# A trunk layer on eight cores: order of the first step, the post-norm folded with the modulation, doubled value tiles, states ahead of up

## The chip, the cores and the metric

The kernel runs as one program on all 8 cores of one Trainium2 chip (two dies, cores 0 to 3 and 4 to 7). The cores do not talk to each other. The time is the device time of the slowest core in microseconds; each profile is one execution, and its rows are those of one core.

## The reference, cut to what matters

One layer of a hybrid backbone in float32 for 128 context tokens and 1024 latent tokens, width 1024:

```python
h   = rms_norm(x, n1_pre) * (1 + sc1) + sh1        # mod = silu(cond) @ ada_w + ada_b, split in six
q, k, v, g_ret, u_a, u_b, gate_ret, gate_conv = split(h @ w_in)
o   = bidirectional_retention(rope(q) * dk**-0.5, rope(k), v)   # 4 heads of 256, cached states; returns final states
ret_out  = (silu(g_ret) * head_group_norm(o, gn_w)) @ ret_w_out
conv_out = silu(layer_norm(depthwise_conv31(u_a * sigmoid(u_b)))) @ conv_w_out
mixed = sigmoid(gate_ret) * ret_out + sigmoid(gate_conv) * conv_out
x   = x + g1 * rms_norm(mixed @ w_mix_out, n1_post)             # the post-norm
h2  = rms_norm(x, n2_pre) * (1 + sc2) + sh2
a, gl = split(depthwise_conv3(h2 @ ffn_w_up))                   # 2 x 2816
x   = x + g2 * rms_norm((silu(a) * gl) @ ffn_w_down, n2_post)
```

## The kernel before

Seven cores own 147 latent tokens each, core 7 the 128 context tokens. Every core reads the whole sequence (x_seq, 8 tiles of 128 rows) for keys and values, and its own rows with a halo (x_own, 180 rows) for the rest. From the first norm on, tiles are transposed: features on the 128 partitions, tokens along the free axis, so the own part is 8 tiles of 128x150 to 128x180.

The order of all engines is one list written by hand, JOBS. TensorE goes through it job by job. The other engines walk the same list with a lag (`walk`, a table from kind of job and lag to a function), so a job's work on VectorE can stand one to three jobs behind TensorE's or up to four ahead of it (lag -4). Weights come as 222 chunks of 512 KB on SP's queue in the order of the jobs, into eight buffers W; each waits until the chunk eight before it is used. Matmul results go to eight PSUM banks, pairs for keys, mix_tok, norm and cached, four single ones in turn for the rest.

**Start.** ScalarE squares and sums the rows of each sequence tile (token_group 0 to 2), VectorE scales them. For each k of 8: VectorE forms two columns of the modulation by a product of a 128x1024 chunk with c_row and a sum along it (ada_sum(k), L1055, two instructions); TensorE transposes eight 128x128 blocks (turn 2k and 2k+1, the two halves of the tokens); ScalarE applies shift and scale (hf, L750) and rounds to h_hi (L667); VectorE makes h_lo = hf - h_hi (L1083) and for the first tile a copy h0. Keys are computed to float32 quality from three products, W_hi h_hi + W_hi h_lo + W_lo h_hi. `key_step(i, k)` adds the k-th part of key tile i (0 or 1) into a pair of banks: 6 matmuls of 512 columns, behind turn 2k+3. W_hi is a ScalarE copy (split_hi), W_lo a subtraction, for key 0 and 1 on GpSimd (L965). The own rows are squared and scaled (token_group(3)) behind turn 1; own_turn(k) transposes them, from k = 2 on.

The waits that this part hangs on, before:

```python
parts = {...("ada", -4): lambda n: ada_sum(n) if 0 < n < KT else None, ("turn", 0): turn, ...}   # VectorE
def key_step(i, k):                               # TensorE
    if k == 0: ...; pe.wait_ge(w_lo_ok, SPLIT_NO[job] + 1)
    pe.wait_ge(h_lo_ok, 2 * k + 2)                # both halves of the tokens
```

With lag -4, ada_sum(1) stands ahead of turn 0 on VectorE, and ada_sum(2) just behind turn 1. c_k below is the k-th chunk: 0, 1 are ada 0's, 2, 3 the weights of key 0 and 1, 4, 5 ada 1's, and so on; x_own was issued ahead of chunk 6, tab (tables for rope, masks, distances, 1.8 MB) ahead of chunk 16.

**Post-norm.** mix_out(i) (8 matmuls on 150 columns) gives tile i of the mixer's output. ScalarE makes mo = gain1 * result (gain1 = g1 * n1_post), its square and the square of the result; VectorE forms mo * x and adds the three to running sums. norm(0) averages four sums over the partitions on TensorE; from them row_a = 1 / rms (ready at r_ready) and, through row_b, the factor of the second norm without x + ... having been formed. Then x1 = mo * row_a + x, four tiles on VectorE and four on GpSimd (over() repeats the row), then for each tile h2 = x1 * scale2 * row_b on VectorE (L1365, scale2 = (1 + sc2) * n2_pre) and h2 += sm on GpSimd (L1010, sm = the masked shift). up(0) waits for h2 tile by tile. Beside this TensorE has value(4) to value(7) (8 matmuls each) and state(4), state(5): products of kT with v32, the values scaled by the decay of either direction, 512 columns. v32 has one buffer, so ScalarE's value copy of the next head waits for the state products of the last. state(6), state(7) stand behind up(1). State results are copied by ScalarE to two buffers st_sb and stored by its own queue; the copy of state n waits for the store of state n-2.

**End.** down, a last norm, y in three parts (4, 2, 2 tiles), each stored when it is ready; out_y is [8, 128, 148], so a partition of a tile is a run of 592 bytes.

## Time and profile before

| | us |
|---|---|
| device time, median of 3 runs (lowest, highest) | 568.56 (567.94, 568.85) |
| device time of the profiled execution | 568.57 |
| spans of its cores 0 to 7 | 566.6, 566.8, 565.9, 565.9, 566.1, 562.6, 566.0, 565.4 |
| TensorE matmuls on 150 columns from m and h2, 832 records | 109.7 in all, 0.13 each |
| VectorE product of 150 columns (mo * xO) | 0.32 |
| ScalarE copy or square with scale of 150 columns in mix_out; its idle time per tile | 0.39; 1.20 |
| state store, issue to landing (median) | 3.9 |
| first key rotation (L1110) and first decay argument (L1144) start, core 1 | 65.67, 80.35 |
| matmul records of up(0) and up(1), 32, on core 4 | 7.09 |
| last y ready on core 1, on core 4 | 560.92, 563.14 |

The span runs from a core's first to its last instruction; the device time has 1.8 us around it. Core 1 is the profile's core unless a row says otherwise. TensorE's granted clock is a share of 2.4 GHz.

### The profile page before, as it was taken

To read this page: it belongs to the slowest core of one execution; us is meant where nothing else is said; L and a number is where in the kernel's file an instruction comes from. 1 tells how busy PE (TensorE), PEld (TensorE's weight loads), DVE (VectorE), ACT (ScalarE), POOL (GpSimd) and SP (SyncE) were. 2 spreads that over 40 slices of the span, in tenths; PEclk is the share of its full clock that TensorE was granted. 3 is DMA by queue.
4 is the path that set the end of the run, shared out by engine and by line. 5 is a ranking of instruction groups with operands and counts; after the bars stand their busy time and mean duration, and the time that the engine had idled before them with its cause. 6 is when DMAs were issued, how large, how long until landed. Compare 5 with 4: busy or idle time off the path is not lost.

```text
span 566.8 us, 9059 instructions; the slowest of 8 cores (562.6 to 566.8 us)
## 1 busy us (share of the span) xinstructions
PE 521.7 (92%) x3562; PEld 491.5 (87%) x3562; DVE 348.0 (61%) x773; ACT 182.8 (32%) x367; POOL 59.0 (10%) x62
## 2 busy tenths in 40 slices
PE   2269999999999999999999989999989999999991
PEld 0258887987889999999999989999969999999991
DVE  2698689685998499998898563124563444441003
ACT  6768712021102342322221264502343323332100
POOL 0210206115161200000000000000130000000000
PEclk9999999999999999999999999999989999999996
DMA  8999664677477467744778767988858888888822
GB/s 250 335 338 329 222 213 150 202 210 219 159 222 254 149 221 218 229 141 120 260 227 258 241 202 226 273 261 245 249 199 236 260 261 251 266 254 262 265 73 43
DMA packets 37949, 127.38 MB, mean 225 GB/s; under 512 B 3934, under 2 KB 8030, under 8 KB 37779
## 3 DMA queue, kind: packets, MB, share of 16 engines
q1 hardware_dynamic: 34691, 124.09, 70.7%
q10 hardware_dynamic: 3216, 2.71, 1.5%
q8 instruction: 28, 0.46, 0.3%
q14 instruction: 14, 0.11, 0.1%
...
## 4 chain that ended last, share of the span: by engine, by line
PE 78%; DVE 12%; DMA 3%; ACT 3%; SPq 1%; issue 1%; POOL 0%; ACTq 0%; DVEq 0%; POOLq 0%
PE ps L435 76%; DMA W<-chunks 3%; DVE K L1132 1%; DVE K L1112 1%; DVE t L1110 1%; DVE t L1111 1%; PE ps L473 1%; SPq L417 1%; DVE M L1145 1%; DVE W L1055 1%; SPq L425 0%; ACT conv_y L873 0%; ACT L820 0%; ACT M L771 0%; DVE gn_v L1257 0%
## 5 line engine op out<-in xcount | busy, mean ns | idle before, releaser
L435 PEld LDWEIGHTS ps<-m,W 128*128 128x128 f32 x832 | 108.3, 191 | 5.0 <-issue 3.1
L435 PE MATMUL ps<-m,W 128*128 128x150 f32 x832 | 109.7, 293 | 2.6 <-POOL m L1010 1.8
L435 PE MATMUL ps<-hO,W 128*128 128x150 f32 (+1 forms) x768 | 107.0, 299 | 0.5 <-ACT sig_r L820 0.5
L435 PEld LDWEIGHTS ps<-hO,W 128*128 128x128 f32 x768 | 106.0, 188 | 1.0 <-ACT sig_r L820 0.7
L1199 DVE SCALAR_TENSOR_TENSOR conv_y<-u,vec,conv_y 128x150 f32<-128x150 f32 x240 | 70.1, 369 | 0.0
L1055 DVE SCALAR_TENSOR_TENSOR W<-W,c_row 128x1024 f32<-128x1024 f32 x48 | 60.8, 1313 | 2.3 <-DMA W<-chunks 2.2
L435 PE MATMUL ps<-h_hi,W_hi 128*128 128x512 f32 x128 | 42.3, 412 | 7.5 <-DVE h_lo L1083 7.5
L1373 DVE SCALAR_TENSOR_TENSOR cv<-ps,vec,cv 128x148 f32<-128x148 f32 x44 | 16.4, 372 | 50.3 <-ACT cv L919 50.3
L435 PE MATMUL ps<-g,W 128*128 128x148 f32 x352 | 44.5, 289 | 0.0
L435 PEld LDWEIGHTS ps<-g,W 128*128 128x128 f32 x352 | 44.4, 190 | 0.0
L435 PE MATMUL ps<-h_lo,W_hi 128*128 128x512 f32 x128 | 40.4, 398 | 0.0
L435 PE MATMUL ps<-h_hi,W_lo 128*128 128x512 f32 x128 | 40.4, 397 | 0.0
L965 POOL TENSOR_TENSOR W_lo<-W,W_hi 128x1024 fp32r<-128x1024 f32 x10 | 25.1, 2513 | 115.4 <-ACT W_hi L667 115.4
L919 ACT ACTIVATE cv<-ps,vec 128x148 f32<-128x148 f32 x44 | 20.9, 474 | 44.9 <-PE ps L435 44.9
L435 PEld LDWEIGHTS ps<-h_hi,W_hi 128*128 128x128 f32 x128 | 23.7, 192 | 12.9 <-issue 8.8
L667 ACT ACTIVATE W_hi<-W 128x1024 fp32r<-128x1024 f32 x16 | 16.9, 1055 | 47.7 <-PE ps L435 45.4
L435 PEld LDWEIGHTS ps<-h_hi,W_lo 128*128 128x128 f32 x128 | 24.6, 192 | 5.4
L435 PEld LDWEIGHTS ps<-h_lo,W_hi 128*128 128x128 f32 x128 | 24.6, 192 | 5.3
L435 PE MATMUL ps<-P_hi,W_hi 128*128 128x300 f32 x128 | 28.4, 303 | 0.0
L435 PE MATMUL ps<-P_hi,W_lo 128*128 128x300 f32 x128 | 28.0, 300 | 0.0
L435 PE MATMUL ps<-P_lo,W_hi 128*128 128x300 f32 x128 | 27.8, 299 | 0.0
L473 PE MATMUL ps<-ident,x_all 128*128 128x128 f32 x64 | 10.5, 316 | 15.8 <-DVE x_all L1070 15.8
...
## 6 DMA issues: line engine op xcount, KB each, us to landing
W<-chunks SPq DMA_DIRECT2D x222, 512.0 KB, 5.2
...
out_y<-y SPq DMA_DIRECT2D x2, 148.0 KB, 5.4
```

Source lines behind the costliest of these rows:

```text
L417: sp.dma_start(x_all[:, t, :], a["x_seq"][t * P:(t + 1) * P, :]).then_inc(x_in[t], 16)
L435: mm = lambda out, l, r_, start, stop: pe.matmul(out, l, r_, start=start, stop=stop)
L473: last = pe.transpose(ps[:, b, t * P:(t + 1) * P], x_all[:, 4 * half + t, k * P:(k + 1) * P], ident[:, :])
L667: copy = lambda dst, src, **kw: act.activation(dst, src, ACT.Copy, **kw)
L919: act.activation(cv[:, 2 * kind + j % 2, :], ps[:, b, 1:1 + OUTW], ACT.Identity, bias=V("fdb", f), scale=V("fdw", 2 * FKT + f)).then_inc(c ...
L965: pool.tensor_tensor(W_lo[s % NSPLIT][:, :, :], W[c % NRAW][:, :, :], Fv(W_hi[s % NSPLIT][:, :, :]), ALU.subtract).then_inc(w_lo_ok, 1)
L1055: dve.scalar_tensor_tensor(out=w, in0=w, scalar=1.0, in1=c_row[:, :], op0=ALU.mult, op1=ALU.mult, accum_out=ada_cols[:, tile:tile + 1]).th ...
L1110: dve.tensor_tensor(cross(lower), src(upper), sin(upper), ALU.mult)
L1111: dve.tensor_tensor(cross(upper), src(lower), sin(lower), ALU.mult)
L1112: dve.tensor_tensor(dst, src(slice(0, P)), cos, ALU.mult).then_inc(free[b], 1)
L1199: dve.scalar_tensor_tensor(out=conv_y[:, f, :], in0=u[:, f, w:w + MID], scalar=V("taps", w * KT + f), in1=conv_y[:, f, :], op0=ALU.mult, o ...
L1373: then(dve.scalar_tensor_tensor(out=x, in0=ps[:, b, 0:OUTW], scalar=V("fdw", f), in1=x, op0=ALU.mult, op1=ALU.add))
```

## The change

- SP: x_own is issued ahead of chunk 4; tab in two parts, up to the rope tables and dfin ahead of chunk 18, the rest behind chunk 21, with a semaphore of its own that the first decay argument waits for.
- Start: on VectorE both first W_lo splits, and ada_sum(1) and the second split behind h_lo of turn 1; on ScalarE the second split_hi behind h_hi of turn 0; own rows squared behind turn 1, their means behind the split, roots and norms behind turn 2. key_step goes by halves of the tokens, each with its own wait.
- Post-norm: ms = result * gain1 * scale2 and xs = x * scale2 are made tile by tile in mix_out; then h2 = (ms * row_a + xs) * row_b + sm, tiles 0 to 3 finished by VectorE, tiles 4 to 7 with GpSimd's adds. x1 is formed afterwards on GpSimd for the last residual. mix_out signals by mo_ok what was signalled with the bank.
- v32 has two buffers by head; states 4 to 7 all stand ahead of up(0).
- out_y is [128, 8, 148]: a run is 4 or 2 tiles long (2368 or 1184 bytes).

```diff
-JOBS += [...("value", _i)...] + [("state", 2 * EARLY), ("state", 2 * EARLY + 1)]
-JOBS += [("up", 0), ("up", 1), ("state", 2 * EARLY + 2), ("state", 2 * EARLY + 3)] + [("up", _n) for _n in range(2, 2 * FKT)]
+JOBS += [...("value", _i)...] + [("state", _i) for _i in range(2 * EARLY, 2 * HEADS)]
+JOBS += [("up", _n) for _n in range(2 * FKT)]
@@ sync
-                if c == CHUNK_OF["ada", 2]:
+                if c == CHUNK_OF["ada", 1]:
                     sp.dma_start(x_own[:, 0, :], a["x_own"][0:P, :]).then_inc(x_in[8], 16)
                     sp.dma_start(x_own[0:OWN_REST, 1, :], a["x_own"][P:WIDE, :]).then_inc(x_in[9], 16)
-                if c == CHUNK_OF["ada", KT - 1]:
-                    sp.dma_start(tab[:, :], a["tab"]).then_inc(tab_in, 16)
+                if c == CHUNK_OF["ada", KT - 1] + 2:
+                    sp.dma_start(tab[:, 0:TAB["mask"]], a["tab"][:, 0:TAB["mask"]]).then_inc(tab_in, 16)
+                if c == CHUNK_OF["query", 1] + 1:
+                    sp.dma_start(tab[:, TAB["mask"]:NTAB], a["tab"][:, TAB["mask"]:NTAB]).then_inc(late_tab_in, 16)
...
-                sp.dma_start(out_y[tiles].rearrange("k p n -> p k n"), y[:, tiles, :]).then_inc(y_out, 16)
+                sp.dma_start(out_y[:, tiles, :], y[:, tiles, :]).then_inc(y_out, 16)
@@ tensor, key_step
-                pe.wait_ge(h_lo_ok, 2 * k + 2)
-                for n, (w, h) in enumerate(((W_hi, h_hi), (W_hi, h_lo), (W_lo, h_hi))):
-                    for half in range(2):
+                for half in range(2):
+                    pe.wait_ge(h_lo_ok, 2 * k + half + 1)
+                    for n, (w, h) in enumerate(((W_hi, h_hi), (W_hi, h_lo), (W_lo, h_hi))):
@@ scalar
             for n in range(3):
-                token_group(n)
+                token_squares(n)
+                token_roots(n)
             split_hi(SPLITS[0])
-            split_hi(SPLITS[1])
@@ value
-                if h:
-                    act.wait_ge(*filled(("state", 2 * h - 1)))
-                copy(v32[:, 0, cols], ps[:, b, 0:P], scale=w_fin[:, h:h + 1])
+                if h >= 2:
+                    act.wait_ge(*filled(("state", 2 * h - 3)))
+                copy(v32[:, h % 2, 0, cols], ps[:, b, 0:P], scale=w_fin[:, h:h + 1])
@@ turn
+                if n == 0:
+                    split_hi(SPLITS[1])
                 if n == 1:
-                    token_group(3)
+                    token_squares(3)
+                if n == 2:
+                    token_roots(3)
@@ mix_out
+                copy(xs[:, i, :], xO[:, i, :], scale=scale2[:, i:i + 1])
                 act.wait_ge(*filled(job))
...
-                act.activation(terms[:, i % 2, 1, :], ps[:, b, 0:MID], ACT.Square, scale=gain1[:, i:i + 1]).then_inc(free[b], 1)
+                act.activation(terms[:, i % 2, 1, :], ps[:, b, 0:MID], ACT.Square, scale=gain1[:, i:i + 1]).then_inc(mo_ok, 1)
+                copy(ms[:, i, :], ps[:, b, 0:MID], scale=gain_s[:, i:i + 1]).then_inc(free[b], 1)
@@ gpsimd
-            split_lo(SPLITS[0])
-            split_lo(SPLITS[1])
@@ norm
-                    half = slice(KT // 2, KT)
                     pool.wait_ge(r_ready, 1)
-                    then(pool.tensor_tensor(mo[:, half, :], mo[:, half, :], over(row_a[:, :], KT // 2), ALU.mult))
-                    pool.tensor_tensor(x1[:, half, :], mo[:, half, :], xO[:, half, :], ALU.add).then_inc(x1_half, 1)
-                    for k in range(KT):
-                        pool.wait_ge(sm_ok, k + 1)
-                        pool.wait_ge(h2_sc, k + 1)
+                    for tiles in (slice(2, 4), slice(4, KT)):
+                        then(pool.tensor_tensor(ms[:, tiles, :], ms[:, tiles, :], over(row_a[:, :], tiles.stop - tiles.start), ALU.mult))
+                        pool.tensor_tensor(ms[:, tiles, :], ms[:, tiles, :], xs[:, tiles, :], ALU.add).then_inc(ms_ok, 1)
+                    pool.wait_ge(h2_sc, 1)
+                    for k in range(4, KT):
                         pool.tensor_tensor(h2[:, k, :], h2[:, k, :], sm[:, k, :], ALU.add).then_inc(h2_ok, 1)
+                    then(pool.tensor_tensor(mo[:, :, :], mo[:, :, :], over(row_a[:, :], KT), ALU.mult))
+                    pool.tensor_tensor(x1[:, :, :], mo[:, :, :], xO[:, :, :], ALU.add).then_inc(x1_ok, 1)
@@ vector
             ada_sum(0)
+            split_lo(0)
@@ turn
                 if n == 1:
-                    token_group(3)
+                    ada_sum(1)
+                    split_lo(1)
+                    token_means(3)
+                if n == 2:
+                    token_norms(3)
@@ norm
-                half = slice(0, KT // 2)
-                then(dve.tensor_tensor(mo[:, half, :], mo[:, half, :], over(row_a[:, :], KT // 2), ALU.mult))
-                then(dve.tensor_tensor(x1[:, half, :], mo[:, half, :], xO[:, half, :], ALU.add))
+                first, second, rest = slice(0, 2), slice(2, 4), slice(4, KT)
+                then(dve.tensor_tensor(ms[:, first, :], ms[:, first, :], over(row_a[:, :], 2), ALU.mult))
+                dve.tensor_tensor(ms[:, first, :], ms[:, first, :], xs[:, first, :], ALU.add)
                 dve.wait_ge(n_root, 2)
                 then(dve.reciprocal(row_b[:, :], row_b[:, :]))
                 then(dve.tensor_tensor(row_b[:, :], row_b[:, :], T("mask", MID0, MID), ALU.mult))
-                for k in range(KT):
-                    if k == KT // 2:
-                        dve.wait_ge(x1_half, 1)
-                    dve.scalar_tensor_tensor(out=h2[:, k, :], in0=x1[:, k, :], scalar=scale2[:, k:k + 1], in1=row_b[:, :],
-                                             op0=ALU.mult, op1=ALU.mult).then_inc(h2_sc, 1)
+                dve.wait_ge(sm_ok, KT)
+                for n, tiles in enumerate((first, second)):
+                    if n:
+                        dve.wait_ge(ms_ok, 1)
+                    then(dve.tensor_tensor(h2[:, tiles, :], ms[:, tiles, :], over(row_b[:, :], 2), ALU.mult))
+                    dve.tensor_tensor(h2[:, tiles, :], h2[:, tiles, :], sm[:, tiles, :], ALU.add).then_inc(h2_ok, 2)
+                dve.wait_ge(ms_ok, 2)
+                dve.tensor_tensor(h2[:, rest, :], ms[:, rest, :], over(row_b[:, :], KT - 4), ALU.mult).then_inc(h2_sc, 1)
```

## Rows read from the trace of the kernel before

**Rows 1.** The page: engine totals and the chain that ended last.

```profile
PE 521.7 (92%) x3562; PEld 491.5 (87%) x3562; DVE 348.0 (61%) x773; ACT 182.8 (32%) x367; POOL 59.0 (10%) x62
...
PE 78%; DVE 12%; DMA 3%; ACT 3%; SPq 1%; issue 1%; POOL 0%; ACTq 0%; DVEq 0%; POOLq 0%
```

**Rows 2.** Stretches of core 1: start to end, length, busy us; PEclk, DMA share, GB/s.

```profile
38.50:65.60 27.10, 27.10 (x144) 21.62 (x143) 21.05 (x41) 22.49 (x42) 0.00 (x0) 1.00 0.98 326
...
417.00:555.00 138.00, 137.70 (x1056) 136.00 (x1055) 43.16 (x120) 36.13 (x87) 2.27 (x5) 0.99 0.75 228
```

**Rows 3.** Timeline of core 1, 24 to 40 us: start us, us, instructions.

```profile
24.63 1.06 ACT L667 ACTIVATE W_hi<-W 128x1024 fp32r<-128x1024 f32 x1 [0.23 <-DMA W<-chunks]
...
26.25 0.78 ACT L750 ACTIVATE hf<-ps,sh,hscale 128x512 f32<-128x512 f32 x1
...
27.06 0.63 ACT L667 ACTIVATE h_hi<-hf 128x512 fp32r<-128x512 f32 x1
...
28.88 2.92 DVE L1055 SCALAR_TENSOR_TENSOR W<-W,c_row 128x1024 f32<-128x1024 f32 x1 [0.36 <-DMA W<-chunks]
...
33.30 1.19 PE L435 MATMUL ps<-h_hi,W_hi 128*128 128x512 f32 x2 [7.47 <-DVE h_lo L1083]
...
34.02 1.41 DVE L1070 TENSOR_SCALAR x_own<-x_own,rst 128x1024 f32<-128x1024 f32 x2
...
34.29 1.05 PE L435 MATMUL ps<-h_lo,W_hi 128*128 128x512 f32 x2
...
35.35 1.21 DVE L1055 SCALAR_TENSOR_TENSOR W<-W,c_row 128x1024 f32<-128x1024 f32 x1
...
37.78 1.28 DVE L1083 TENSOR_TENSOR h_lo<-hf,h_hi 128x512 fp32r<-128x512 f32 x2
...
39.99 0.63 PE L435 MATMUL ps<-h_lo,W_hi 128*128 128x512 f32 x2
```

**Rows 4.** The W_lo splits on VectorE, by tile: duration ns min/median/max.

```profile
L1222 DVE TENSOR_TENSOR W_lo<-W,W_hi x6: 1209/1222/1226, 247.1 to 278.1; 128x1024 fp32r<-128x1024 f32 x6
```

**Rows 5.** Timeline of core 1, 408 to 420 us.

```profile
408.71 1.35 POOL L1004 TENSOR_TENSOR mo<-mo,row_a 128x600 f32<-128x600 f32 x1 [215.87 <-DVE row_a L1350]
...
409.30 0.94 DVE L1354 TENSOR_TENSOR row_b<-row_b,row_a 128x150 f32<-128x150 f32 x1
...
410.50 1.75 DVE L1357 TENSOR_TENSOR mo<-mo,row_a 128x600 f32<-128x600 f32 x1
...
412.08 1.88 PE L435 MATMUL ps<-v,kT 128*128 128x512 f32 x4
...
412.29 0.78 DVE L1358 TENSOR_TENSOR x<-mo,xO 128x600 f32<-128x600 f32 x1
...
413.11 1.09 DVE L1360 RECIPROCAL row_b<-row_b 128x150 f32<-128x150 f32 x1
...
415.11 4.16 POOL L1010 TENSOR_TENSOR m<-m,sm 128x150 f32<-128x150 f32 x8 [3.49 <-DVE m L1365]
```

**Rows 6.** Groups of GpSimd by line and form: busy us, mean ns.

```profile
L992 POOL COPY pacc<-P 128x150 f32<-128x150 f32 x4 | 1.2, 308 | 22.3 <-DVE P L1173 22.3
```

**Rows 7.** TensorE in up(0) and up(1): core 1, core 0, a stretch of core 1.

```profile
415.75 6.98 PE L435 MATMUL ps<-m,W 128*128 128x150 f32 x32 [1.79 <-POOL m L1010]
...
416.48 6.14 PE L435 MATMUL ps<-m,W 128*128 128x150 f32 x32 [1.80 <-POOL m L1010]
...
418.00:419.00 1.00, 1.00 (x5) 0.94 (x5) 0.44 (x1) 0.00 (x0) 1.00 (x3) 0.50 0.51 176
```

**Rows 8.** Last y and its stores (KB, us to landing): core 1, then core 4.

```profile
560.45 0.47 DVE L1345 TENSOR_TENSOR y<-y,x 128x296 f32<-128x296 f32 x1
...
out_y<-y SPq DMA_DIRECT2D x2, 148.0 KB, 5.4
...
562.67 0.47 DVE L1345 TENSOR_TENSOR y<-y,x 128x296 f32<-128x296 f32 x1
...
out_y<-y SPq DMA_DIRECT2D x2, 148.0 KB, 2.9
```

More of the change, by code:

```diff
@@ L146 @@
 JOBS += [("mix_out", _k) for _k in range(KT)]
-JOBS += [("value", 2 * EARLY), ("norm", 0)] + [("value", _i) for _i in range(2 * EARLY + 1, 2 * HEADS)] + [("state", 2 * EARLY), ("state", 2 * EARLY + 1)]
-JOBS += [("up", 0), ("up", 1), ("state", 2 * EARLY + 2), ("state", 2 * EARLY + 3)] + [("up", _n) for _n in range(2, 2 * FKT)]
+JOBS += [("value", 2 * EARLY), ("norm", 0)] + [("value", _i) for _i in range(2 * EARLY + 1, 2 * HEADS)] + [("state", _i) for _i in range(2 * EARLY, 2 * HEADS)]
+JOBS += [("up", _n) for _n in range(2 * FKT)]
 JOBS += [("down", _k) for _k in range(KT)] + [("norm", 1)]
@@ L265, in build @@
         scale2 = sb("scale2", [P, KT])
+        gain_s = sb("gain_s", [P, KT])
         gain2 = sb("gain2", [P, KT])
@@ L283, in build @@
         kT = sb("kT", [P, HEADS, DK])
-        v32 = sb("v32", [P, 2, DV])
+        v32 = sb("v32", [P, 2, 2, DV])
         st_sb = sb("st_sb", [P, 2, 2 * DV])
@@ L331, in build @@
         terms, sums = r("terms", [P, 2, 3, MID]), r("sums", [P, 4, MID])
-        h2 = m
+        h2, ms, xs = m, part, x1
         xO = at("xO", [P, KT, MID], u_at)
@@ L362, in build @@
         m_ok, sm_ok, x_sq_ok, sq_ok, sum_ok, sum_step = (sem(n) for n in ("m_ok", "sm_ok", "x_sq_ok", "sq_ok", "sum_ok", "sum_step"))
-        n_arg, n_root, r_ready, x1_half, h2_sc, h2_ok = (sem(n) for n in ("n_arg", "n_root", "r_ready", "x1_half", "h2_sc", "h2_ok"))
+        n_arg, n_root, r_ready, ms_ok, x1_ok, mo_ok, h2_sc, h2_ok = (sem(n) for n in ("n_arg", "n_root", "r_ready", "ms_ok", "x1_ok", "mo_ok", "h2_sc", "h2_ok"))
         cv0, silu_ok, g_ok, out_ok, last_sq = (sem(n) for n in ("cv0", "silu_ok", "g_ok", "out_ok", "last_sq"))
@@ L540, in state @@
                 bank_free(b, USE[job])
-                mm(ps[:, b, :], kT[:, h, d * P:(d + 1) * P], v32[:, :, :].rearrange("p a n -> p (a n)"), True, True).then_inc(full[b], 1)
+                mm(ps[:, b, :], kT[:, h, d * P:(d + 1) * P], v32[:, h % 2, :, :].rearrange("p a n -> p (a n)"), True, True).then_inc(full[b], 1)
             def decay_sum(_):
@@ L726, in value @@
                     act.wait_ge(lg_exp, 2)
[L727 to L731 removed]
+                if h >= 2:
+                    act.wait_ge(*filled(("state", 2 * h - 3)))
+                copy(v32[:, h % 2, 0, cols], ps[:, b, 0:P], scale=w_fin[:, h:h + 1])
+                copy(v32[:, h % 2, 1, cols], ps[:, b, 0:P], scale=w_fin[:, HEADS + h:HEADS + h + 1]).then_inc(free[b], 1)
             def own_turn(k):
@@ L1072, in _, with split_lo @@
             for n in range(3):
-                token_group(n)
+                token_means(n)
+                token_norms(n)
             dve.wait_ge(cs_ok, 1)
             ada_sum(0)
+            def split_lo(s):
+                dve.wait_ge(w_hi_ok, s + 1)
+                dve.tensor_tensor(W_lo[s][:, :, :], W[CHUNK_OF["key", s] % NRAW][:, :, :], Fv(W_hi[s][:, :, :]), ALU.subtract).then_inc(w_lo_ok, 1)
+            split_lo(0)
             def turn(n):
@@ L1098, in gains @@
                     dve.tensor_tensor(gain1[:, :], mod2[:, 0:KT], V("n1post", 0, KT), ALU.mult)
-                    dve.scalar_tensor_tensor(out=scale2[:, :], in0=mod2[:, 2 * KT:3 * KT], scalar=1.0, in1=V("n2pre", 0, KT),
-                                             op0=ALU.add, op1=ALU.mult).then_inc(gains_ok, 1)
+                    then(dve.scalar_tensor_tensor(out=scale2[:, :], in0=mod2[:, 2 * KT:3 * KT], scalar=1.0, in1=V("n2pre", 0, KT),
+                                                  op0=ALU.add, op1=ALU.mult))
+                    dve.tensor_tensor(gain_s[:, :], gain1[:, :], scale2[:, :], ALU.mult).then_inc(gains_ok, 1)
                 elif n == 3 * KT - 1:
@@ L1311, in mix_out @@
             def mix_out(i):
-                dve.wait_ge(*freed(("mix_out", i)))
+                dve.wait_ge(mo_ok, i + 1)
                 then(dve.tensor_tensor(terms[:, i % 2, 2, :], mo[:, i, :], xO[:, i, :], ALU.mult))
@@ L1459 @@
     r = run_bass_kernel_spmd(nc, maps, core_ids=list(range(CORES))).results
-    rows = [np.asarray(x["out_y"]).reshape(D, OUTW).T for x in r]
+    rows = [np.asarray(x["out_y"]).transpose(2, 1, 0).reshape(OUTW, D) for x in r]
     latent = np.concatenate([rows[c][:OWN] for c in range(CORES - 1)])[:LAT]
```

34 lines of the change are left out of this document (20 added, 14 removed).

## The prediction, made before the changed kernel was run

> **What bounds the kernel now.** I read the page first. TensorE is busy 521.7 of 566.8 us and makes 78% of the chain that ended last [rows 1], so time is won only where TensorE waits or is held. The stretches [rows 2] say where that counts: from 417 to 555 us it is busy 137.7 of 138 us, so what is won before 417 arrives at the end whole; from 38.5 to 65.6 it is full too, with VectorE at 21.05 of 27.10. The timeline then shows the gaps. The change touches three: the start (7.47 us ahead of the first key matmul [rows 3]), the post-norm (ahead of the first up matmuls, and inside them) and the last stores.
>
> **The start.** Before, VectorE runs ada_sum(1) ahead of the h_lo of turns 0 and 1. Its second sum starts with chunk 5 at 28.88 and takes 2.92 us beside GpSimd's W_lo split, against 1.21 alone; so TensorE starts at 33.30 [rows 3]. The change takes h_lo 0 and 1 first, puts both splits on VectorE (1.22 us each [rows 4]), and moves the own rows' load (0.72 MB) ahead of chunks 4 and 5. At the 326 GB/s of [rows 2] these then land 2.2 us later, chunk 5 at 31.1.
> I add up core 1. ScalarE: sh and hscale of turn 0 as now, hf 0.78 at 26.0, h_hi 0.63, 27.4; the second W_hi split, now in between, 1.06, 28.5; hf and h_hi of turn 1, 29.9. VectorE: h_lo 1 at 30.6; ada_sum(1) 2 x 1.2, 33.0; split 1.3, 34.3; means 0.2; ada_sum(2) 2.4, 36.9; h_lo 2 with its copy 0.8, 37.7; own rows, two reciprocals (0.35) and 1.41, 39.5; h_lo 3, 0.6, 40.1. Before, it ended at 39.06 [rows 3]. So the first matmul comes 5 us earlier (28.4) and step 0 over k ends 1.4 us earlier (split at 34.4, then 6 x 0.43, 37.0, against 38.4), but h_lo 3 comes 1.0 us later: the freed time is filled by a split and by the moved norms. The order by halves lets 3 of the 12 matmuls of step 1 run before it, 3 x 0.23. Step 1 ends at 40.1 + 0.15 + 9 x 0.23 = 42.3; before, 39.06 + 0.4 + 12 x 0.23 = 42.2. After it VectorE has its slack of 6 us again [rows 2]. I take 0. Bounds: 1.4 gained if VectorE were no limit; the loss is the clock's, rival 3.
> At nothing: the split table. DMA is full to 65.6 either way (0.98 [rows 2]); the rope part is wanted by the first rotation at 65.7, the late part (1.5 MB, issued behind chunk 21 at about 50) by the decay arguments at 80.4; were that cover gone, VectorE would stand by as much as it is late. SP waits for nothing it did not wait for before. The two v32 buffers free ScalarE from a wait that held no matmul before 412.
>
> **The post-norm.** Before, with r_ready at 408.6: VectorE makes row_b, then mo*row_a and x1 of the lower half (1.75 and 0.78), reciprocal 1.09, mask 0.32, eight scalings, and GpSimd follows with eight adds of 0.52, 415.11 to 419.27 [rows 5]. up(0) follows GpSimd and ends at 419.27 + 0.4 = 419.7, where 16 matmul records alone take 2.05 (0.13 each, table above). States 6 and 7 (4 x 0.43, from half of the row at 412.08) stand behind up(1). So TensorE is empty from 413.96 and then held.
> The rows show a lock: the product of 600 took 1.75 while GpSimd worked, the sum of 600 took 0.78 after it; a product of 150 took 0.94 [rows 5] where such a one takes 0.32. I let the engines take turns, one instruction each. GpSimd needs 0.31 for 150 and 1.35 for 600 [rows 5, 6], so about 0.65 for 300. New: GpSimd ms(2:4) product to 409.35; VectorE's product of row_b 409.6, n_arg 410.0; GpSimd's add 410.2; VectorE ms(0:2) product 0.47 (as y of 296, below), 410.6; GpSimd's product of the upper four, 411.9; VectorE's add, 412.3; GpSimd's add, 413.6, beside the reciprocal, 413.4; mask 413.9; h2(0:2) 2 x 0.47, 414.9; h2(2:4) 415.8; scaling of the upper four 0.8, 416.7; GpSimd's four adds of 0.52, 418.8. TensorE has four states instead of two, 412.08 to 415.5, then k 0 to 3 at once and k 7 at 418.8: up(0) ends at 419.2. Before, 419.7 with 1.7 of states to come, 421.4. Gain 2.2 us. Bounds: with no lock up(0) ends at 415.5 + 2.05 = 417.6, gain 3.8; if VectorE's add is held until GpSimd's last has ended, all is 1.0 later, gain 1.2. I take 2.2, since in [rows 5] VectorE got its turn between two GpSimd instructions (the 0.94 ends at 410.24, GpSimd's first at 410.06).
> To it comes the clock. On core 1 the granted clock was 0.50 from 418, behind that gap, on core 0 it stayed 1.00; the 32 records of up(0) and up(1) took 6.98 against 6.14 us after 1.8 us of waiting on both [rows 7], and core 4 looks like core 1 (table above). With states in the gap I expect this loss of 0.9 to go: core 1 and 4 win 3.1, core 0 2.2.
> By the Trainium skill (SBUF — State Buffer, "Who interferes with whom") a VectorE instruction with two SBUF inputs and a GpSimd one that reads SBUF exclude each other, and the first to issue keeps the port pair to its end. By that rule the gain is the 2.2 above, without it 3.8; the rows agree with it.
> At nothing, with the cover: two more ScalarE copies a tile in mix_out (0.39 each; it idles 1.2 of each 2.05 us tile, and the last copy is behind mo_ok). gain_s, one 128 x 8 product far ahead. mo*row_a and x1 of all tiles, on GpSimd behind its adds, about 5.5 us: they can hold VectorE's first product g as long, but the bank is freed before g, so no up waits. The ScalarE copies of states 6 and 7 wait for the stores of 4 and 5 (3.9 us to land) with cv of up(0) queued behind them: cv at about 420, its bank free at 421.4, up(4) wants it at 425.3. Cover 3.9 us; past it TensorE stands by the rest.
>
> **The end.** The last y is ready at 560.92 on core 1 and its last store lands after 5.4 us; on core 4, at 563.14, after 2.9 [rows 8]. The new layout has runs of 1184 or 2368 bytes instead of 592. Bounds 0 and 2.5 (the difference of these rows); core 4 stores when the others have finished, so part of the 5.4 is the crowd's and stays. I take 0.8 for the crowd, 0 for core 4.
>
> **Sum.** The profiled execution took 568.57 us, 1.8 more than its slowest span of 566.8; the median of the runs is 568.56, so nothing to correct. By spans: core 0, 566.6 - 2.2 - 0.8 = 563.6; core 1, 566.8 - 3.1 - 0.8 = 562.9; core 4, 566.1 - 3.1 = 563.0. The slowest, 563.6, plus 1.8: **565.4 us**.
>
> **Rivals.**
> 1. The heavy lock with unchanged stores: 566.6 - 1.2 + 1.8 = 567.2. For it the 1.75 us, against it the turn at 410.24.
> 2. All hidden: middle 3.8, start 0.5, stores 1.5: 562.6. It needs GpSimd's adds of k 4 to 7 before TensorE comes to them.
> 3. The clock at the start. Two matmuls take 1.05 us at 34.3 and 0.63 at 40.0 [rows 3], starts 0.43 and 0.23 apart: the levels of 1.2 and 2.4 GHz (the clock column prints 1.00 all the while). The new start is six matmuls, a gap of 2.4 us, six more, eight transposes, three. If the lower level lasts through step 1, nine matmuls lose 0.2 each: 567.2. If through a second step too (12 x 0.2 and 8 x 0.1), 5.1 are lost and the kernel is slower, 570.5; it decides from two steps on. For it: nothing is continuous before 34.4. Against: from 34.4 to 39.9 TensorE is nearly unbroken, as long as before from 33.3 until the level rose.
> The Trainium skill (TensorE: Matmul & The Clock Gate, "What's actually happening") has TensorE at 1.2 GHz by default until work is sustained; by it, if the broken start counts for nothing, the time is 567.2.
> 4. The start does bring what its order promises, 1.4: 564.0.
>
> **Chances.** Forecast 0.50 (own range 564.2 to 566.6); rival 1 0.13; rivals 2 and 4 0.17; rival 3 0.12 short and 0.05 long; 0.03 for a late store or table. 8 in 10 lie between 562.8 and 568.4. A measurement can tell 0.2%, 1.1 us. Faster (under 567.4): forecast, 2, 4, most of 1, half of short 3: 0.82; same 0.11; slower 0.07.
>
> **What would show it.** First h_hi matmul near 28.4 and a gap of about 2.4 us ahead of the second key tile; h_lo 3 near 40.1; the key rotation within 0.5 us of 65.7; state matmuls unbroken from 412 to 415.5; up(0) ending near 419; granted clock 1.00 behind it; last stores under 5.4. The prediction falls if the rotation starts after 67, or VectorE's add on ms is not before 413.

## The result, and the profile after

The changed kernel takes 562.1 us (562.12, 562.06 and 561.8), the kernel before 568.25 (567.92 to 568.85); the ratio is 0.9886, 95% interval 0.9869 to 0.9902. The forecast was 565.4 us, with a range of 562.8 to 568.4. The direction was right, and the time lies 0.7 us below the range. A fourth execution ran in a slower state (595.86 us, cores 0 to 3 at mean granted clocks of 0.915 to 0.958); it and others like it are left out of all ratios. The profiled execution took 562.12 us, its slowest core is core 4 with a span of 560.3 us; its page, totals and chain, against [rows 1]:

```profile
span 560.3 us, 9066 instructions; the slowest of 8 cores (558.6 to 560.3 us)
...
PE 521.2 (93%) x3562; PEld 490.0 (87%) x3562; DVE 346.4 (62%) x773; ACT 187.4 (33%) x383; POOL 57.6 (10%) x60
...
PE 77%; DVE 13%; ACT 4%; DMA 3%; SPq 1%; issue 1%; POOL 0%; ACTq 0%; DVEq 0%
```

TensorE does the same work (521.2 us against 521.7) in a span 6.5 us shorter: what went was waiting. Where it went is read by dividing each core's time at marks of its own timeline: first transpose, first key rotation, the matmul of the first norm, that of the last norm, the last y, the end of the span. Spans are printed to 0.1 us, so the last row is good to 0.05.

| us | before: core 0 | core 1 | core 4 | other five | after: core 0 | core 1 | core 4 | other five |
|---|---|---|---|---|---|---|---|---|
| first transpose to rotation | 47.80 | 47.26 | 49.31 | 46.93 to 47.68 | 46.51 | 46.53 | 47.68 | 46.49 to 47.01 |
| rotation to first norm | 339.93 | 339.94 | 339.94 | 339.88 to 339.98 | 339.93 | 339.92 | 339.95 | 339.93 to 339.99 |
| first norm to last norm | 148.99 | 149.83 | 149.95 | 148.98 to 149.57 | 146.41 | 146.41 | 146.41 | 146.41 to 146.42 |
| last norm to last y | 5.49 | 5.48 | 5.49 | 5.48 to 5.49 | 5.51 | 5.51 | 5.51 | 5.51 |
| last y to end | 5.79 | 5.88 | 2.96 | 2.93 to 5.69 | 2.25 | 2.20 | 2.20 | 2.20 to 2.31 |

On core 0 the three differences are 1.29, 2.58 and 3.54 us, and the first transpose itself came 0.61 earlier, of which the change moves nothing: 8.0 in all, 566.6 to 558.6. On core 4 they are 1.63, 3.54 and 0.76, less 0.10: 5.8, 566.1 to 560.3.

**The start.** The timeline of core 1, against [rows 3] (start, duration, instruction):

```profile
28.50 0.77 PE L438 MATMUL ps<-h_hi,W_hi 128*128 128x512 f32 x1 [2.55 <-DVE h_lo L1105]
...
29.80 0.69 DVE L1105 TENSOR_TENSOR h_lo<-hf,h_hi 128x512 fp32r<-128x512 f32 x1 [1.45 <-ACT h_hi L670]
30.41 1.22 DVE L1065 SCALAR_TENSOR_TENSOR W<-W,c_row 128x1024 f32<-128x1024 f32 x1
...
32.70 1.22 DVE L1095 TENSOR_TENSOR W_lo<-W,W_hi 128x1024 fp32r<-128x1024 f32 x1
...
33.98 0.79 PE L438 MATMUL ps<-h_hi,W_hi 128*128 128x512 f32 x1 [1.78 <-DVE W_lo L1095]
...
36.99 0.34 DVE L1082 RECIPROCAL rst<-ssq 128x1 f32<-128x1 f32 x2
37.36 1.41 DVE L1085 TENSOR_SCALAR x_own<-x_own,rst 128x1024 f32<-128x1024 f32 x2
...
38.70 0.68 DVE L1105 TENSOR_TENSOR h_lo<-hf,h_hi 128x512 fp32r<-128x512 f32 x1
...
38.83 0.63 PE L438 MATMUL ps<-h_lo,W_hi 128*128 128x512 f32 x1
...
39.57 0.40 PE L438 MATMUL ps<-h_hi,W_hi 128*128 128x512 f32 x1
39.80 0.39 PE L438 MATMUL ps<-h_lo,W_hi 128*128 128x512 f32 x1
```

The first key matmul starts at 28.5 and not 33.3; the second key tile waits 1.78 us for its W_lo; h_lo 3 stands behind the own rows. The last three rows show the clock: matmuls of 512 columns last 0.63 at 38.83, 0.40 and 0.39 from 39.57 on.

Core 4 had been the late one. Its two sums of ada 1 before, then its wait for h_lo 3 after the change:

```profile
28.40 1.98 DVE L1055 SCALAR_TENSOR_TENSOR W<-W,c_row 128x1024 f32<-128x1024 f32 x1 [3.12 <-DMA W<-chunks]
...
30.31 3.36 DVE L1055 SCALAR_TENSOR_TENSOR W<-W,c_row 128x1024 f32<-128x1024 f32 x1
```

```profile
40.61 0.50 PE L438 MATMUL ps<-h_hi,W_hi 128*128 128x512 f32 x1 [0.53 <-DVE h_lo L1105]
```

Before, VectorE waited 3.12 us for the chunk, and the sums took 1.98 and 3.36 us beside GpSimd (2.92 for the second on core 1); h_lo 0 and 1 stood behind both. After the change they stand ahead, and the first key matmul of core 4 comes at 29.69 in place of 35.17.

The clock came late on cores 2, 3 and 6. Core 2 (start to end, length, busy us of PE, PEld, DVE, ACT, POOL, then the granted clock):

```profile
36.00:38.00 2.00, 2.00 (x9) 1.60 (x8) 1.93 (x7) 1.31 (x4) 0.00 (x0) 0.50 0.92 350
38.00:40.00 2.00, 2.00 (x8) 1.65 (x7) 2.00 (x4) 1.55 (x3) 0.00 (x0) 0.50 0.93 354
```

It rose at 40.5 there. From the first key matmul to the rotation these three cores needed 36.94, 36.83 and 36.78 us, the other five 36.51 to 36.55. The rise stood 11.3 to 11.6 us behind the first key matmul on the three, 9.1 to 10.9 on the five: the late clock cost 0.2 to 0.4.

**The middle.** The timeline of core 4, against [rows 5]; this core's first norm stands 0.57 us later than that of core 1 before (part is the tile of ms, and the x in part<-part,x the one of xs):

```profile
409.28 0.77 POOL L1014 TENSOR_TENSOR part<-part,row_a 128x300 f32<-128x300 f32 x1 [216.20 <-DVE row_a L1378]
...
410.12 0.82 POOL L1015 TENSOR_TENSOR part<-part,x 128x300 f32<-128x300 f32 x1
...
410.48 0.79 DVE L1385 TENSOR_TENSOR part<-part,row_a 128x300 f32<-128x300 f32 x1
...
410.90 1.58 POOL L1014 TENSOR_TENSOR part<-part,row_a 128x600 f32<-128x600 f32 x1
411.31 1.50 DVE L1386 TENSOR_TENSOR part<-part,x 128x300 f32<-128x300 f32 x1
...
412.56 1.57 POOL L1015 TENSOR_TENSOR part<-part,x 128x600 f32<-128x600 f32 x1
412.65 3.60 PE L438 MATMUL ps<-v,kT 128*128 128x512 f32 x8
412.74 1.08 DVE L1388 RECIPROCAL row_b<-row_b 128x150 f32<-128x150 f32 x1
...
414.34 0.47 DVE L1394 TENSOR_TENSOR m<-part,row_b 128x300 f32<-128x300 f32 x1
...
416.09 1.19 PE L438 MATMUL ps<-m,W 128*128 128x150 f32 x8
...
416.25 0.78 DVE L1397 TENSOR_TENSOR m<-part,row_b 128x600 f32<-128x600 f32 x1
417.11 1.88 POOL L1018 TENSOR_TENSOR m<-m,sm 128x150 f32<-128x150 f32 x4 [2.98 <-DVE m L1397]
...
418.62 0.60 ACT L670 ACTIVATE st_sb<-ps 128x512 f32<-128x512 f32 x1 [3.19 <-DMA out_state<-st_sb]
...
420.78 0.47 ACT L932 ACTIVATE cv<-ps,vec 128x148 f32<-128x148 f32 x1 [0.46 <-ACT st_sb L670]
```

The eight state matmuls (two for each state) fill 412.65 to 416.25, and the eight of k 0 to 3 of up(0) follow at once. VectorE's sum of 300 columns lasts 1.50 us, until 412.81, and ends 0.33 after GpSimd's product of 600 (412.48), while GpSimd's next has begun: the engines took turns. Core 1 in the microsecond that had 0.50 in [rows 7] (length, busy us of PE, PEld, DVE, ACT, POOL, then the granted clock):

```profile
418.00:419.00 1.00, 1.00 (x9) 1.00 (x10) 0.00 (x0) 0.60 (x1) 1.00 (x1) 1.00 0.04 12
```

**The end.** Core 4, last y and last stores (KB, us to landing), against [rows 8]:

```profile
557.63 0.47 DVE L1373 TENSOR_TENSOR y<-y,x 128x296 f32<-128x296 f32 x1
...
out_y<-y SPq DMA_DIRECT2D x2, 148.0 KB, 1.8
```

The last stores land after 1.8 us, on core 1 before it was 5.4.

### The profile page after: what moved, and what is told of

It reads as the page before. It is cut to its first block, busy times and chain, and to the rows that moved or that the text cites. A ratio compares the mean times of both kernels' runs of the same rounds, so it can differ in the third digit from the quotient of the medians.

```text
span 560.3 us, 9066 instructions; the slowest of 8 cores (558.6 to 560.3 us)
## 1 busy us (share of the span) xinstructions
PE 521.2 (93%) x3562; PEld 490.0 (87%) x3562; DVE 346.4 (62%) x773; ACT 187.4 (33%) x383; POOL 57.6 (10%) x60
## 4 chain that ended last, share of the span: by engine, by line
PE 77%; DVE 13%; ACT 4%; DMA 3%; SPq 1%; issue 1%; POOL 0%; ACTq 0%; DVEq 0%
PE ps L438 75%; DMA W<-chunks 3%; DVE K L1159 1%; DVE K L1139 1%; DVE t L1137 1%; DVE t L1138 1%; PE ps L476 1%; DVE W L1065 1%; SPq L418 1%; DVE M L1173 1%; ACT conv_y L882 0%; ACT L829 0%; ACT M L780 0%; DVE gn_v L1285 0%; DVE m_tmp L1172 0%
## 5 line engine op out<-in xcount | busy, mean ns | idle before, releaser
L438 PEld LDWEIGHTS ps<-m,W 128*128 128x128 f32 x832 | 106.8, 189 | 2.6 <-POOL m L1018 1.1
L438 PE MATMUL ps<-m,W 128*128 128x150 f32 x832 | 107.7, 291 | 1.1 <-DVE m L1332 0.8
L438 PE MATMUL ps<-h_hi,W_hi 128*128 128x512 f32 x128 | 53.3, 416 | 6.2 <-DVE h_lo L1105 4.5
L1065 DVE SCALAR_TENSOR_TENSOR W<-W,c_row 128x1024 f32<-128x1024 f32 x48 | 58.9, 1276 | 0.0
L438 PE MATMUL ps<-h_hi,W_lo 128*128 128x512 f32 x128 | 51.0, 398 | 0.0
L438 PE MATMUL ps<-h_lo,W_hi 128*128 128x512 f32 x128 | 50.8, 397 | 0.0
L932 ACT ACTIVATE cv<-ps,vec 128x148 f32<-128x148 f32 x44 | 20.9, 474 | 40.5 <-PE ps L438 38.5
L978 POOL TENSOR_TENSOR W_lo<-W,W_hi 128x1024 fp32r<-128x1024 f32 x8 | 18.8, 2360 | 122.2 <-ACT W_hi L670 122.2
L438 PE MATMUL ps<-P_hi,W_hi 128*128 128x300 f32 x128 | 28.4, 303 | 0.0
L476 PE MATMUL ps<-ident,x_all 128*128 128x128 f32 x64 | 10.9, 325 | 16.1 <-DVE x_all L1085 16.1
```

Of the source, the lines that this page charges most:

```text
L438: mm = lambda out, l, r_, start, stop: pe.matmul(out, l, r_, start=start, stop=stop)
L476: last = pe.transpose(ps[:, b, t * P:(t + 1) * P], x_all[:, 4 * half + t, k * P:(k + 1) * P], ident[:, :])
L932: act.activation(cv[:, 2 * kind + j % 2, :], ps[:, b, 1:1 + OUTW], ACT.Identity, bias=V("fdb", f), scale=V("fdw", 2 * FKT + f)).then_inc(c ...
L978: pool.tensor_tensor(W_lo[s % NSPLIT][:, :, :], W[c % NRAW][:, :, :], Fv(W_hi[s % NSPLIT][:, :, :]), ALU.subtract).then_inc(w_lo_ok, 1)
L1065: dve.scalar_tensor_tensor(out=w, in0=w, scalar=1.0, in1=c_row[:, :], op0=ALU.mult, op1=ALU.mult, accum_out=ada_cols[:, tile:tile + 1]).th ...
```

## The experiments

Each kernel was compared with the kernel before on the same chip in five rounds; "last y to end" is taken as in the table above, over all eight cores.

### The layout of the output alone

```diff
-                sp.dma_start(out_y[tiles].rearrange("k p n -> p k n"), y[:, tiles, :]).then_inc(y_out, 16)
+                sp.dma_start(out_y[:, tiles, :], y[:, tiles, :]).then_inc(y_out, 16)
-    out_y = nc.dram_tensor("out_y", [KT, P, OUTW], ...)
+    out_y = nc.dram_tensor("out_y", [P, KT, OUTW], ...)
```

> The kernel before with only the new output layout [128, 8, 148] (runs of 2368 and 1184 bytes instead of 592). Theory A (the short runs themselves made the last stores slow): the last stores land after 1.8 to 2.2 us on every core as in the changed kernel, cores that stored in 5.4 us win 3.3 us, the time falls by 1.5 to 3.3 us, less where one late core is the slowest. Theory B (the last stores were slow because the cores store at once; the layout is worth 0.8): landing 4.5 us on most cores, time 0.5 to 0.8 us lower.

Measured: ratio 0.9940 [0.9918, 0.9961], which is 3.4 us; last y to end 2.17 to 2.33 us on every core. The layout alone brings about half of the change (0.60 of 1.14%).

### The old order, with a pitch of 768 bytes

```diff
+    sp.dma_start(out_y[tiles, :, 0:OUTW].rearrange("k p n -> p k n"), y[:, tiles, :])     # out_y [KT, P, 192]
```

> The kernel before with the old order of the output but each run of 592 bytes at a pitch of 768 bytes, so no two runs touch in a block of 64 or 256 bytes; as many runs of the same size. Theory A1 (number and size of the runs decides): landing stays 4.5 to 5.5 us, time as before. Theory A2 (runs of neighbours that share a block hold each other up): landing falls to 2 to 3 us, time 1.5 to 3 us lower. Theory B: as before.

Measured: 0.9980 [0.9964, 0.9997]; last y to end 3.15 to 5.47. Runs that touch no common place are still slow on most cores.

### The new order, with gaps

```diff
+    sp.dma_start(out_y[:, tiles, 0:OUTW], y[:, tiles, :])                                  # out_y [P, KT, 160]
```

> The kernel before with the new order of the output, [128, 8, 160], of which 148 are written: runs stay 592 bytes in number and size, at a pitch of 640 bytes, and each of the 128 partitions has a block of its own. Theory A1 (number and size of the runs): landing as before, 4.5 to 5.5 us, no gain. Theory A2 (shared blocks, or neighbouring partitions writing side by side): landing 2 to 3 us, the gain of the new layout without its longer runs.

Measured: 0.9969 [0.9953, 0.9986]; 2.64 to 4.95. So the new order alone doesn't bring the 2.2 us. (Some gain is there: the mean over the cores was 3.9 us here, 4.5 with the pitch of 768, and 4.6 to 5.5 in the six profiles with the old layout. Why is not shown.) Up to here number, length and ends of the runs (592 bytes each) had always changed together; I took the number for the cause.

### The changed kernel with the old layout

The diff is that of the first experiment, undone in the changed kernel.

> The changed kernel with the old output layout alone put back. Theory A: the last stores take 5 us again on the cores that end together (they now end within 1.8 us of each other, so perhaps on all), time 3 us above the changed kernel, about 565.1. Theory B: landing 2.5 to 3 us, time within 1 us of 562.1, and what I missed lies in the start and the middle.

Measured: 0.9919 [0.9896, 0.9943], 565.8 us; last y to end 4.06 to 5.62. Without the layout the stores are as slow as before, and the layout, put back, takes 1.9 to 3.4 us off the last segment, core by core. The ratio is better than the parts below make it (start and middle, 0.55% together), at the edge of its interval; so the layout's worth inside the changed kernel is known less well than alone: 1.3 to 1.9 us by the ratios (against 0.9896 and 0.9886 of the changed kernel, on other chips), 1.9 to 3.4 by the segments.

### The start alone

The parts of the change under "sync" (x_own, tab), "tensor, key_step", and on the other engines splits, sums and own rows; the rest as before.

> The kernel before with the start's part alone: order of loads, split table, both first W_lo splits on VectorE, ada_sum(1) and own rows behind turn 1, key_step by halves. My prediction: key rotation within 0.5 us of before on each core, time 0 to 0.5 us lower. Rival (the profile of the changed kernel suggests it): the cores whose chunks land late win most, because VectorE's sums no longer stand ahead of h_lo and no longer run beside GpSimd; key rotation 0.6 us earlier on an ordinary core and 1.5 us on the latest, the time of the slowest core 1 to 1.5 us lower. Clock rival: the lower level stays longer and eats it, time as before or above.

Measured: 0.9989 [0.9970, 1.0007]: not to be told from no change in the time. First transpose to rotation was 46.46 to 47.23 us, against 46.93 to 49.31 before. The best core gains 0.5 us, and the late ones are less late. One profile each can't say how much of that is chance, but all profiles together can: over the 11 with the old order the segment has a median of 47.36 us and its latest core lies at 48.8 in the mean; over the five with the new order (this one, the old store, the changed kernel twice, and the one with VectorE's addition below) it is 46.76 and 47.8. So the new start is worth 0.6 us on a middling core and about 1.1 on the latest, which is too little for this run's interval to show.

### The states ahead of up, with two v32 buffers

```diff
-JOBS += [...] + [("state", 2 * EARLY), ("state", 2 * EARLY + 1)]
-JOBS += [("up", 0), ("up", 1), ("state", 2 * EARLY + 2), ("state", 2 * EARLY + 3)] + [("up", _n) for _n in range(2, 2 * FKT)]
+JOBS += [...] + [("state", _i) for _i in range(2 * EARLY, 2 * HEADS)]
+JOBS += [("up", _n) for _n in range(2 * FKT)]
-        v32 = sb("v32", [P, 2, DV])
+        v32 = sb("v32", [P, 2, 2, DV])
```

> The kernel before with states 4 to 7 ahead of up(0) and two value tiles, old post-norm. By my account TensorE then has 3.45 us of states from the end of the values instead of 1.9 and its empty 1.8 us goes: 1.5 to 1.7 us from norm(0) to norm(1) on every core, and where the granted clock fell to 0.50 behind the gap another 0.9. If the clock does not fall because of the gap, it still falls on some cores. Against it: if ScalarE's copies, waiting for the stores, hold TensorE, no gain.

Measured: 0.9960 [0.9949, 0.9971]; first norm to last norm 147.25 to 147.28 on every core, 1.7 less than the best of before and 2.7 less than the worst.

### The post-norm alone

ms, xs, gain_s, the two norms and mo_ok of the change; states and v32 as before.

> The kernel before with the new post-norm alone (ms, xs, tiles split 2, 2, 4), states 6 and 7 still behind up(1). First h2 tiles are there 0.9 us after the reciprocal instead of 0.9 to 4.6 for all eight; up(0) ends 0.4 to 0.6 us earlier by my turn-by-turn account, so 0.5 us from norm(0) to norm(1), and a gap ahead of up(0) stays at about 1 to 1.8 us, so the clock still falls to 0.50 on some cores. If the lock were lighter than I took it: 1.5 us or more.

Measured: 0.9984 [0.9974, 0.9994]; 148.11 to 148.13 on seven cores and 149.31 on core 2. Core 2 shows the clock (columns as above):

```profile
418.00:419.00 1.00, 0.83 (x5) 0.55 (x4) 0.80 (x2) 0.48 (x2) 0.12 (x1) 1.00 0.03 11
419.00:420.00 1.00, 0.57 (x3) 0.41 (x3) 0.00 (x0) 0.14 (x1) 1.00 (x3) 0.88 0.74 255
420.00:421.00 1.00, 1.00 (x5) 1.00 (x5) 0.00 (x0) 0.00 (x0) 1.00 (x3) 0.50 0.76 262
```

The quicker norm leaves the gap in TensorE's work, and one core still falls to 0.50 behind it; core 4, with 0.88 and 0.50 us of work in 418:419 and 419:420, keeps 1.00. With the states in the gap, alone or with the norm, no core did.

### Both of the middle

> Both parts of the middle without start and stores. As in the changed kernel: norm(0) to norm(1) 146.4 us against 149.0 before (149.8 to 149.95 on cores whose clock fell), that is 2.6 and 3.4 to 3.5; if the parts only add up, e6 and e7 must sum to this. Granted clock 1.00 from 410 to 425 on all cores.

Measured: 0.9956 [0.9941, 0.9972]; 146.40 to 146.44 on every core. Against 148.98 the parts gave 1.72 and 0.86, the two together 2.56: they add. With layout 0.60%, middle 0.44% and start 0.11% the sum is 1.15%, the whole change 1.14%. Each of these has an interval of about 0.15 to 0.2% either way, and the kernel with the old layout did not fit the sum well, so that it comes out to a hundredth is luck.

### Runs of 640 bytes, as many as before

```diff
-        y = r("y", [P, KT, OUTW])
+        y = r("y", [P, KT, 160])
-                sp.dma_start(out_y[tiles].rearrange("k p n -> p k n"), y[:, tiles, :])
+                sp.dma_start(out_y[tiles, :, 0:160].rearrange("k p n -> p k n"), y[:, tiles, :])   # out_y [KT, P, 192]
```

> The kernel before, in its old order (a tile of the output after another), but each run is 640 bytes (160 columns are copied and stored, 12 of them are stale and not used) at a pitch of 768 bytes, so that every run begins and ends on a multiple of 64 bytes. As many runs as before (1024), 8% more bytes. If what the short runs cost is that their ends fall inside a 64-byte block, the last stores are as quick as in the new layout: y to the end of the span 2.2 to 2.5 us, ratio near 0.994. If it is the number and length of the runs, it stays near the spread of 592-byte runs at that pitch: 3.2 to 5.5 us, ratio near 0.998.

Measured: 0.9959 [0.9945, 0.9972]; last y to end 2.36 to 2.65. As many runs as before, more bytes, old order, and nearly as quick as the new layout: my explanation by the number of runs fell.

### Eight stores of one tile in the new layout

```diff
-                sp.dma_start(out_y[:, tiles, :], y[:, tiles, :]).then_inc(y_out, 16)
+                for k in range(tiles.start, tiles.stop):
+                    sp.dma_start(out_y[:, k, :], y[:, k, :]).then_inc(y_out, 16)
```

> The kernel before with the output in the new order [128, 8, 148], but each tile stored by a transfer of its own, eight in place of three: the same places in memory as in the new layout, in runs of 592 bytes. If the length of the runs decides, the last stores are as slow as before or slower: y to the end 3 to 6 us, ratio 0.998 to 1.003. If it was the order of the places in memory, 2.2 to 2.6 us, ratio near 0.994.

Measured: 1.0003 [0.9993, 1.0012]; 3.58 to 5.16. The same places in memory, cut into 592 bytes, lose the whole gain, but not for the runs alone: on core 0 the eight issues keep SP until 1.9 us after the last y, where three had ended 0.4 us after it (core 1 before), so some 1.5 us of the 3.58 to 5.16 is issuing. The stores themselves land after 1.7 to 2.9 us, against 1.8 to 1.9 in the new layout. This run alone would not decide.

### The 640-byte kernel, storing 592 or 608 bytes of each run

```diff
-    out_y[tiles, :, 0:160] ... y[:, tiles, :]
+    out_y[tiles, :, 0:148] ... y[:, tiles, 0:148]      # the next one: 0:152
```

> The kernel with 160-wide output tiles in SBUF and a pitch of 768 bytes in memory, but only 148 columns, 592 bytes, of each run are stored: the ends of the runs fall inside a 64-byte block again (9.25 blocks), all else is as with 640 bytes. If the ends inside a block are the cause: y to the end 3 to 5.5 us, ratio near 0.998. If it was the pitch in SBUF: 2.3 to 2.6 us, ratio near 0.996.

> As the last, with 152 columns, 608 bytes, of each run: 9.5 blocks of 64 bytes, 19 of 32. If blocks of 64 bytes count: as slow as 592 bytes, 3 to 5.5 us. If blocks of 32 bytes count: 2.3 to 2.6 us.

Measured: with 592 bytes 0.9981 [0.9972, 0.9991] and 2.87 to 5.04 us; with 608 bytes 0.9958 [0.9945, 0.9971] and 2.30 to 2.69. The stores of core 4, first with 592, then with 608 bytes (KB, us to landing):

```profile
out_y<-y SPq DMA_DIRECT2D x1, 296.0 KB, 3.7
out_y<-y SPq DMA_DIRECT2D x2, 148.0 KB, 4.1
```

```profile
out_y<-y SPq DMA_DIRECT2D x1, 304.0 KB, 2.7
out_y<-y SPq DMA_DIRECT2D x2, 152.0 KB, 2.3
```

Sixteen more bytes in each of as many runs, at the same pitch on both sides, and the last stores land in 2.3 us instead of 4.1; over the eight cores it is 2.0 to 2.5 instead of 2.4 to 4.5. So it is the 592 bytes, and not number, order or pitch of the runs. 592 is 18.5 times 32, 608 is 19 times and 9.5 times 64. My reading is that a run costs if it begins or ends inside a piece of 32 bytes: before, and in every slow kernel, each run does; the runs of 608, 640, 1184 and 2368 bytes don't, and an end inside a piece of 64 costs nothing. But every length that cost time here is the one of 592 bytes, and all that did not are longer, so a plain limit of length between 592 and 608 bytes fits as well. A run of 576 bytes, or one of 616, would tell; neither was stored. Nor do these runs say whether the reading side (SBUF) or the writing side (memory) counts, since both were cut alike.

### The changed kernel again, and two more edits

```diff
-                if n == 2:
+                if n == 3:
                     token_norms(3)                                     # VectorE, own rows
-                    pool.wait_ge(h2_sc, 1)                             # GpSimd, norm
-                    for k in range(4, KT):
-                        pool.tensor_tensor(h2[:, k, :], h2[:, k, :], sm[:, k, :], ALU.add).then_inc(h2_ok, 1)
+                    pool.wait_ge(h2_ok, KT)
+                dve.wait_ge(h2_sc, 1)                                  # VectorE, norm, at its end
+                dve.tensor_tensor(h2[:, rest, :], h2[:, rest, :], sm[:, rest, :], ALU.add).then_inc(h2_ok, 4)
```

> The changed kernel as it is, on the chip and against the runs of before that the version with two more edits is measured with. Expected as the first time, 0.989, and y to the end of the span 2.2 to 2.3 us on every core.

> The changed kernel with two more edits. The own rows are scaled behind turn 3 and not behind turn 2, so that h_lo 3 does not wait for them (1.41 + 0.35 us): h_lo 3 about 1.7 us earlier than 38.7, but TensorE then reaches it at about 38, and later h_lo catch up; rotation 0 to 0.4 us earlier. And the addition of sm for tiles 4 to 7 is one VectorE instruction of about 0.8 us in place of four GpSimd ones of 1.88 together, so up(0) is let go at about 417.9 in place of 419.0; but then GpSimd's mo*row_a of 1200 columns can start at once and hold VectorE by the port. If neither is taken back: 0.5 to 0.9 us below the changed kernel, ratio near 0.9875. If the start is made up by later work anyway and TensorE is held by the up(0) matmuls themselves: as the changed kernel within 0.2 us.

> The changed kernel with the own rows scaled behind turn 3 and not behind turn 2. If VectorE's queue set the end of step 1 as the prediction has it (h_lo 3 behind 1.41 + 0.35 us of norms), the rotation comes 0.3 to 1.0 us earlier after the first transpose than in the changed kernel (46.5 to 47.3 us there), and the ratio is near 0.9885. If the chunks set it, no difference.

> The changed kernel with the addition of sm for tiles 4 to 7 as one VectorE instruction in place of four on GpSimd. First norm to last norm 146.1 us against 146.4 on every core, ratio near 0.989; nothing at the start.

Measured in one comparison: the changed kernel 0.9896 [0.9882, 0.9909], 562.5 us; with both edits 0.9873 [0.9860, 0.9887], 560.9 us, the fastest kernel here. In another: the norms behind turn 3 alone 0.9876 [0.9860, 0.9892], the addition alone 0.9875 [0.9861, 0.9889]; that chip's kernel before was 1.3 us slower, so these stand beside each other and not beside the first two. In microseconds neither is below the changed kernel (562.5 and 562.6 against 562.1 and 562.5); what each is worth alone is seen in the segments only. By segments: first transpose to rotation 46.11 to 47.46 with the norms moved (five of eight cores under 46.4; in the changed kernel none, 46.48 to 48.64 in its two profiles) and 146.10 to 146.13 from first to last norm with the addition, against 146.41. With both, 46.15 to 46.75 and 146.10 to 146.13. So VectorE's queue did set the end of the start, as the prediction had it, but by less than what was moved: 1.76 us of VectorE's work went behind h_lo 3, and the best core came 0.35 us earlier (46.11 against 46.45, the least of all profiles with the new order). The addition on core 4, both edits:

```profile
414.83 0.78 DVE L1395 TENSOR_TENSOR m<-part,row_b 128x600 f32<-128x600 f32 x1
415.71 0.78 DVE L1397 TENSOR_TENSOR m<-m,sm 128x600 f32<-128x600 f32 x1
...
416.55 3.72 PE L438 MATMUL ps<-m,W 128*128 128x150 f32 x27 [0.71 <-DVE m L1397]
416.57 2.51 POOL L1017 TENSOR_TENSOR mo<-mo,row_a 128x1200 f32<-128x1200 f32 x1 [3.87 <-DVE m L1397]
```

k 4 starts 0.32 us later than in the changed kernel, 11.81 us behind the matmul of the first norm against 11.49, since it now waits for all four tiles; but k 4 to 7 go through without waits between them and end 13.0 behind it against 13.2. The expected 0.3 us came by the segments, and no more.

## Why the prediction was right in part, and where it failed

**The end, the first step that failed.** "Core 4 stores when the others have finished, so part of the 5.4 is the crowd's and stays. I take 0.8 for the crowd, 0 for core 4." Measured: 3.5 on core 0, 3.7 on core 1, 0.8 on core 4, and 3.4 us in the time of the layout alone. The bounds themselves, 0 and 2.5, were too near: they took the lone store of before (2.9 us to landing) as the best a store can be, and after the change it is 1.8 with all cores storing. The reason given, a crowd of cores whose share of the 5.4 stays, fell too: with the new layout all eight cores need 2.2 to 2.3, whatever the others do. That core 4 stored alone was never shown either, because each core's times run from its own first instruction and not from a common one. What the rows show is pairs. In the nine profiles that store 592-byte runs in three stores, the two cores of a pair (0 and 1, 2 and 3, and so on) differ by 0.3 us from last y to end in the mean, cores of different pairs by 1.1. In the profile before, cores 4 and 5 have 2.96 and 2.93 though their last y stand 3.5 us apart (563.14 and 559.67); with the pitch of 768 cores 0 and 1 have 3.2 and 3.1 with their last y at 561.9 and 560.5, among 561.0 to 562.1 on the other six, which need 4.1 to 5.5. What makes one pair quick and another slow stays open. That the 592-byte runs are the cause is shown by the pair of 592 and 608 bytes; that it is their ends is my reading, and what the memory does with a piece that is written in part is not seen in any trace. The Trainium skill (Collectives: The Full Stack, "Rules for kernel authors") asks for buffers of collectives aligned to 32 bytes, which "Prevents HW read-modify-write". The pair of 592 and 608 bytes, in plain stores, would fit a rule of 32 bytes; no run here shows a read-modify-write. With 3.5 in place of 0.8, and 0.8 in place of 0 on core 4, the prediction's own sum gives core 0 560.9, core 1 560.2, core 4 562.2, and 564.0 us with the 1.8 around it.

**The start, the second step that failed.** "I take 0." Foreseen: first key matmul 28.4 (28.50), gap ahead of the second key tile 2.4 (1.78), h_lo 3 at 40.1 (39.38), end of step 1 at 42.3 (41.63), rotation within 0.5 of 65.67 (65.06, 0.6 earlier). On this core what I put too high is each VectorE instruction by a little: sums and split of 1.22 us started 1.15 apart (30.41, 31.56, 32.70), each ahead of the printed end of the last, so the split ended at 33.9 and not at 34.3, h_lo 2 at 37.1 and not at 37.7, and all after it moved with that. The larger error is that I counted by core 1 alone. On core 4 the first chunk of ada 1 came later (a wait of 3.12 us, 1.88 on core 1) and its sums took 1.98 and 3.36 us (1.40 and 2.92), all of it ahead of h_lo 0 and 1; the new order takes it out of the way. In the segments the start gave 1.3 us on core 0 and 1.6 on core 4, the two that had been late before, of 47.8 and 49.3; over all profiles it is 0.6 on a middling core and 1.1 on the latest. This is most of the remainder of the miss: 564.0 less 1.6 on core 4 and 0.4 of the middle is 562.0. On the slowest core, then, the start was a larger term than the store, and that core 4 was late by as much as it was in this very profile is chance.

**The middle.** Foreseen 2.2 on cores with the full clock and 3.1 with the drop, measured 2.58 (core 0) and 3.42 and 3.54 (cores 1 and 4). The turns were right to a tenth at the decisive place: VectorE's sum ended at 412.24 on core 1's scale (412.81 less 0.57), foreseen 412.3. So the exclusion of the two engines holds as it was counted. What was 0.4 too dear stands behind it: GpSimd's four adds took 1.88 us, put at 2.08, and the scaling ahead of them ended 0.25 earlier. The drop of the clock was worth 0.97 by core 4 against core 5 before (149.95, 148.98), put at 0.9, and went on every core, in both profiles of the changed kernel and in those with the states moved. cv of up(0) came at 420.78 behind the wait for the state store, foreseen at about 420, and held no up matmul.

**Rivals.** The first (heavy lock, 567.2) fell by the turn at 412.48. The third (clock at the start) came in small: on core 1 the pace rose at about 39.3 (in [rows 3] it had risen by 39.99) and nine matmuls of step 1 ran 0.23 apart, but on cores 2, 3 and 6 it rose later behind their first key matmul and cost 0.2 to 0.4 us, where the rival had 1.8 (and its longer case adds up to 5.0, not 5.1). The second gave 562.6, nearest to the time, but by other sums: it put the middle at 3.8, the start at 0.5 and the stores at 1.5, and its condition, GpSimd's adds done before TensorE comes to them, was not met (417.67 waits for L1018). The fourth (start 1.4) is about true of cores 0 and 4; the other six gained 0.1 to 0.7. The range ended 0.7 us too high because its likeliest case took one core's start for all and 0.8 for the store.
